# When VectorE makes the low parts of the weights, and where attention's steps lie between the halves of a projection

**Trace summary.** One profiled execution on the slowest core, in us unless ns is written; L12 is line 12 of the kernel. 1 busy time (PEld: TensorE's weight loads), 2 busy tenths in 40 slices (PEclk: granted clock), 3 DMA queues, 4 the chain that ended last, 5 costly groups with the idle time before them and its releaser, 6 DMA issues.

```text
span 1717.1 us, 26934 instructions
## 1 busy us (share of the span) xinstructions
PE 1640.3 (96%) x10312; PEld 1398.2 (81%) x10312; DVE 1276.1 (74%) x2066; ACT 968.9 (56%) x1343; POOL 73.3 (4%) x46
## 2 busy tenths in 40 slices
PE   8988788998999999999999999999998989999997
PEld 3776578998999888888888888788888778788886
DVE  2686666899888899987777766776666787676666
ACT  4555455554455554555555555665556767665556
POOL 0000003532000000000000000000000000000000
PEclk9999898999999999999999999999999999999999
DMA  8643334445655555566656565455544533554552
GB/s 319 248 177 120 100 131 148 148 164 193 195 187 188 179 194 213 191 220 252 219 208 214 193 226 185 166 193 199 191 177 160 196 135 135 184 215 172 196 192 78
DMA packets 53267, 317.86 MB, mean 185 GB/s; under 512 B 5937, under 2 KB 6097, under 8 KB 19218
## 3 DMA queue, kind: packets, MB, share of 16 engines
q1 hardware_dynamic: 51954, 310.08, 51.0%
q0 software_dynamic: 1184, 6.05, 0.9%
HBM read 306.64 MB, written 9.47 MB: 184 GB/s over the span
## 4 chain that ended last, share of the span: by engine, by line
PE 75%; DVE 17%; ACT 5%; issue 1%; DMA 1%; DVEq 0%; ACTq 0%; SPq 0%
PE pb L911 74%; DVE w_lo L1980 4%; DVE ar L1980 4%; ACT ar L1511 2%; DVE ar L1992 2%; ACT w_hi L1511 1%; DVE ar L2136 1%; DVE ar L2342 1%; DVE ar L2339 1%; DMA raw<-in_wall 1%; ACT L1511 1%; DVE ar L2346 1%; DVE sm L2199 0%; DVE ar L1985 0%; ACT HX L1511 0%
## 5 line engine op out<-in xcount | busy, mean ns | idle before, releaser
L1980 DVE TENSOR_TENSOR w_lo<-raw,w_hi 128x1024 fp32r<-128x1024 f32 x471 | 577.3, 1226 | 198.1 <-ACT w_hi L1511 166.6
L1511 ACT ACTIVATE w_hi<-raw 128x1024 fp32r<-128x1024 f32 x498 | 528.7, 1062 | 144.2 <-PE pb L911 103.2
L911 PE MATMUL pb<-HX,w_hi 128*128 128x256 f32 (+1 forms) x2752 | 509.0, 332 | 7.6 <-DVE HX L1980 3.5
L911 PEld LDWEIGHTS pb<-HX,w_hi 128*128 128x128 f32 x2752 | 413.8, 192 | 51.0 <-issue 4.0
L911 PE MATMUL pb<-w_hi,HC 128*128 128x512 f32 (+1 forms) x1648 | 443.9, 391 | 4.4 <-DVE HC L1992 3.3
L911 PEld LDWEIGHTS pb<-w_hi,HC 128*128 128x128 f32 x1648 | 302.3, 188 | 65.2 <-issue 3.8
L1511 ACT ACTIVATE ar<-pb 128x256 f32<-128x256 f32 (+2 forms) x320 | 153.4, 480 | 327.1 <-PE pb L911 221.1
L1980 DVE TENSOR_TENSOR ar<-ar 128x512 bf16<-128x512 bf16 (+7 forms) x494 | 263.3, 568 | 44.9 <-ACT ar L1511 21.3
L911 PE MATMUL pb<-HX,w_lo 128*128 128x256 f32 x1952 | 279.3, 284 | 2.5 <-DVE w_lo L1980 2.2
L911 PEld LDWEIGHTS pb<-HX,w_lo 128*128 128x128 f32 x1952 | 263.9, 192 | 14.5 <-DVE w_lo L1980 3.3
L911 PE MATMUL pb<-w_lo,HC 128*128 128x512 f32 (+1 forms) x824 | 252.9, 388 | 0.0
(11 more groups left out here) (146 smaller groups left out, 688.9 us busy)
## 6 DMA issues: line engine op xcount, KB each, us to landing
raw<-in_wall SPq DMA_DIRECT2D x257, 1024.0 KB, 4.8
ar<-in_wmod SPq DMA_DIRECT2D x24, 512.0 KB, 3.8
act_keep<-ar SPq DMA_DIRECT2D x28, 256.0 KB, 5.6
ar<-act_keep SPq DMA_DIRECT2D x28, 256.0 KB, 5.0
x<-in_wmod SPq DMA_DIRECT2D x8, 512.0 KB, 5.2
ar<-in_bigrows POOLq DMA_DIRECT2D x2, 1024.0 KB, 5.0
ar<-acs_keep POOLq DMA_DIRECT2D x2, 1024.0 KB, 8.8
x<-in_x SPq DMA_DIRECT2D x1, 1024.0 KB, 9.6
```

The source lines that it names most:

```text
L911: return e.matmul(o, l, r, start=start, stop=stop, skip_group_check=True)
L1511: a.did(e.activation(out, in_, func, scale=scale, **kw), sig)
L1980: v.did(e.tensor_tensor(out, a_, b_, op), sig)
```

**Old kernel.**

| | us |
|---|---|
| median of 3 runs | 1717.91 (1717.3 to 1718.87) |
| profiled execution, its time | 1718.86 |
| its span, first to last instruction | 1717.1 |
| mean granted TensorE clock | 0.985 |
| last projection half of the front ends | 211.7 |
| TensorE starts `("out", 0)` | 226.45 |

**Reference program.**

```python
mod = adaln_params(c, w_mod, b_mod); mod_c = adaln_params(c_ctx, w_mod, b_mod)  # silu(c) @ w_mod + b_mod
h = modulate(x, norm1_g, mod[0], mod[1]); hc = modulate(ctx, norm1_g, mod_c[0], mod_c[1])
rq, rk, rv, rg, dq, dk, dv = split(h @ w_in); crq, ..., cdv = split(hc @ w_in)
ret = retention(...)        # 4 heads, both directions, over chunks of the sequence
# differential attention, 4 heads, 2 maps each; q and k: rms_norm, then rotary
s = q @ keys.T * DIFF_D ** -0.5; p = softmax(s); a = p[0] - lam * p[1]; y = a @ vals
x = x + mod[2] * (concat(ret, diff) @ w_out)
```

**Patch.** VectorE's `ahead` gets an argument `late`: at every ("win", n, h) with n >= 1 it stops one half earlier, at ORD[u] + 2. ScalarE's reach stays. Then the steps are placed anew: q transposes ahead of the squares; square, unit 4 and 5 behind ("win", 2, 3) and its evac; k transposes, and with them score 0, one half earlier; from there on one score, weigh and turn behind each half, so that score 7 comes after ("win", 5, 0); the mod blocks from 24 on are spread anew in the same order.

```diff
-    win(2, 0, ("square", 2), ("square", 3), ("unit", 2), ("qturn", 0), ("qturn", 1))
+    win(2, 0, ("qturn", 0), ("qturn", 1), ("square", 2), ("square", 3), ("unit", 2))
     mods(22)
-    win(2, 1, ("rope", 2), ("unit", 3), ("qturn", 2), ("qturn", 3))
+    win(2, 1, ("qturn", 2), ("qturn", 3), ("rope", 2), ("unit", 3))
     mods(23)
-    win(2, 2, ("rope", 3), ("square", 4), ("square", 5))
+    win(2, 2, ("rope", 3))
+    win(2, 3, ("evac", 2), ("square", 4), ("square", 5), ("unit", 4), ("unit", 5))
     mods(24)
-    win(2, 3, ("evac", 2), ("unit", 4))
-    win(3, 0, ("unit", 5))
-    mods(25, 26)
-    win(3, 1, ("kturn", 0), ("kturn", 1))
-    mods(27)
-    win(3, 2, ("kturn", 2), ("kturn", 3), ("score", 0))
-    mods(28)
-    win(3, 3, ("evac", 3), ("score", 1), ("turn", 0))
-    mods(29)
-    steps.extend([("score", 2), ("weigh", 0), ("turn", 1)])
+    win(3, 0, ("kturn", 0), ("kturn", 1))
+    mods(25)
+    win(3, 1, ("kturn", 2), ("kturn", 3), ("score", 0))
+    mods(26)
+    win(3, 2, ("score", 1), ("turn", 0))
+    mods(27, 28)
+    win(3, 3, ("evac", 3), ("score", 2), ("weigh", 0), ("turn", 1))
+    mods(29, 30)
     win(4, 0, ("score", 3), ("weigh", 1), ("turn", 2))
-    mods(30, 31)
-    steps.extend([("score", 4), ("weigh", 2), ("turn", 3)])
-    win(4, 1, ("score", 5), ("weigh", 3), ("turn", 4), ("rope", 4))
-    mods(32, 33)
-    win(4, 2, ("score", 6), ("weigh", 4), ("turn", 5), ("rope", 5))
+    mods(31, 32)
+    win(4, 1, ("score", 4), ("weigh", 2), ("turn", 3), ("rope", 4))
+    mods(33)
+    win(4, 2, ("score", 5), ("weigh", 3), ("turn", 4), ("rope", 5))
     mods(34, 35)
-    win(4, 3, ("evac", 4), ("score", 7), ("weigh", 5), ("turn", 6))
+    win(4, 3, ("evac", 4), ("score", 6), ("weigh", 4), ("turn", 5))
     mods(36, 37)
-    mods(38, 39)
-    steps.extend([("weigh", 6), ("turn", 7), ("rturn", 0)])
-    win(5, 0, ("mask", 0), ("weigh", 7))
-    win(5, 1, ("rturn", 1), ("mask", 1), ("madd", 0))
-    win(5, 2, ("rscore", 0), ("mask", 2), ("dvar", 0), ("madd", 1))
-    win(5, 3, ("added", 1), ("droot", 0), ("rscore", 1), ("evac", 5), ("madd", 2), ("dnorm", 0))
+    win(5, 0, ("score", 7), ("weigh", 5), ("turn", 6))
+    mods(38)
+    win(5, 1, ("weigh", 6), ("turn", 7), ("rturn", 0), ("mask", 0))
+    mods(39)
+    win(5, 2, ("weigh", 7), ("rturn", 1), ("mask", 1), ("madd", 0))
+    win(5, 3, ("rscore", 0), ("mask", 2), ("dvar", 0), ("madd", 1), ("added", 1), ("droot", 0), ("rscore", 1), ("evac", 5),
+        ("madd", 2), ("dnorm", 0))
...
-            def ahead(u, only=False):
+            def ahead(u, only=False, late=0):
...
-                while made < (ORD[u] + 1 if only else REACH[u]):
+                while made < (ORD[u] + 1 if only else REACH[u] - late):
...
-                    ahead(HALF_OF[(name, n, *more)])
+                    ahead(HALF_OF[(name, n, *more)], late=int(n >= 1))
```

**Effect.** The kernel now needs 0.88% less time.

| | median us | runs | ratio to before, 95% interval |
|---|---|---|---|
| before | 1718.2 | 4, 1717.3 to 1718.87 | |
| after | 1703.09 | 4, 1699.81 to 1706.29 | 0.9912 (0.989 to 0.9934) |

What follows compares the result with a forecast made beforehand. Attention was taken as bound by a ring of waits between VectorE and ScalarE (22.4 us for w_hi), no engine full. Out 0 would come 17 us sooner, less 2 for the clock: 15 saved, 1703 us, range 1697 to 1711.

Steps and rivals of the forecast that it cites:

- Before attention: Up to kturn 0: VectorE does two low parts and one mod less, 4.0 us, so kturn 0 at 116.65 instead of 120.66.
- VectorE is full here: Before attention: VectorE has no idle time, so kturn 0 comes when its last unit is done.
- The place called the tightest: Half 12, ("win", 3, 0), before attention: its low part would end at about 107.5 and be wanted at 108.6.
- From kturn 0 to score 0: Start of attention: one half and two turns as before, 8.7 us, so score 0 at 125.4.
- Wait longer, which costs nothing more: TensorE ahead of kturn 0: its wait grows from 1.99 to about 4 to 5 us, at no further cost.
- The 2 us that I took off: Allowance for slow clock after the longer wait before kturn 0 and for worse handoffs: the saving of 17 becomes 15.
- Attention: Steps 0 to 7, each the longer of VectorE's and TensorE's period, sum to 56.9 us; combine 7 ends at 183.4.
- the wait moves: Rival: VectorE waits at combine or maxima instead, attention stays 62.5 us; gain 9.4, 1708.5 us; chance 0.12.
- nothing: Rival: attention takes 62.5 us as now with three extra halves on top; 1716 us, within 2 of before; chance 0.08.
- The rest: Behind combine 7: 10.9 us to the first reading of rscore 0, then 15.2 to out 0 with one owed low part.
- part of the 22.4 us at w_lo lies here too and goes: Between combine 7 and rscore 0: part of VectorE's wait for ScalarE's w_hi vanishes, estimated at 3 us.
- the clock stays low: Rival: TensorE's waits keep its clock low in attention, each half costs 1.3 us more; gain 6.6, 1711.3 us; chance 0.08.

Runs made afterwards that it cites:

- the order alone: New order of steps with late=0, so VectorE reaches as far as in before: 1707.69 us, ratio 0.9941 to before.
- the mods moved back: After, with mod 38 and 39 moved back ahead of (5,0), so that 36 to 39 stand together: 1705.94 us, ratio 0.9931 to before.
- after again: After, run again unchanged on another occasion: 1704.63 us, ratio 0.9918 to before.
- the run with the catching up: After with k transposes behind (3,1), and late=0 at (5,2) so one owed low part is made there: 1695.07 us, ratio 0.9869 to before.
- the one with late=2: After with k transposes behind (3,1), and low parts two halves late from n >= 3: 1701.82 us, ratio 0.9904 to before.

**Why the prediction was right.**

**Before attention: 4.0 us forecast, 2.3 measured.** The step that was off is "up to there VectorE does two low parts and one mod less: 2 x 1.33 + 1.34 = 4.0, so 116.65". One of the two low parts bought nothing (shown above: it lay ahead of a wait that ends at 69.2 by ScalarE's clock, and putting it back leaves kturn 0 where it was). "VectorE is full here" holds from 71 us on, but for 1.4 us at 89, and not for the whole way. Another 0.48 is a wait inside unit 5:

```profile
117.36 0.20 DVE L2003 RECIPROCAL ar<-ar 128x8 f32<-128x8 f32 x1 [0.48 <-DVE ar L1979]
```

It isn't there in the two runs of the new order whose low parts are as early as before in the second and third projection (late=0, and late from n >= 3), nor in the old order with late=1. So it takes both, unit 5 right behind unit 4 and the late low parts; what VectorE waits for isn't shown. 116.65 + 1.33 + 0.48 = 118.46, measured 118.34.

The place called the tightest had no room at all. The low part of half 12 was to end at 107.5 and be wanted at 108.6; it starts at 107.59 and ends at 108.82, and TensorE's load of it waits for it, 0.34 us, the only one from there to out 0 that does:

```profile
107.59 1.23 DVE L1979 TENSOR_TENSOR w_lo<-raw,w_hi 128x1024 fp32r<-128x1024 f32 x1
108.86 0.30 PEld L910 LDWEIGHTS pb<-w_lo,HX 128*128 128x128 f32 x2 [0.34 <-DVE w_lo L1979]
```

**From kturn 0 to score 0: 8.7 forecast, 9.83 measured.** "Wait longer, which costs nothing more" was right of the wait and not of the clock behind it: 5.94 us of idleness, then two turns in 1.97 us (1.55 before) and a half whose first four matmuls take 2.06 and whose second four 1.80. The 2 us that I took off were for this, and it took 1.1 of them here. With the transposes one half later this price is not paid in four profiles of five. Maxima 0 came at 129.33, 2.8 us later than worked out.

**Attention: 56.9 forecast.** From 129.33 to turn 7 at 186.43 it is 57.1. The periods are those of the working: 8.06 three times in a row where TensorE sets it, and VectorE's chain where it does: maxima 5 at 164.98 to maxima 6 at 174.05 is 9.1. Neither "the wait moves" nor "nothing" came: of the rival waits, VectorE's for TensorE's scores is 7.3 us, 5.7 of it ahead of maxima 0.

**The rest: 10.9 and 15.2 forecast.** 186.43 to 196.97 is 10.5, from there to out 0 at 212.30 it is 15.3, with the owed low part in it, which is worth 1.2 to 1.4 by two experiments. The number 3 for "part of the 22.4 us at w_lo lies here too and goes" was an estimate and came out (19.5 less two halves of 2.8 is 13.9, less 3.4 is 10.5), but its reason is only half right. More than half of those 22.4 us lay here, 12.0 of them in three waits:

```profile
197.21 1.22 DVE L1980 TENSOR_TENSOR w_lo<-raw,w_hi 128x1024 fp32r<-128x1024 f32 x1 [4.00 <-ACT w_hi L1511]
...
205.57 1.23 DVE L1980 TENSOR_TENSOR w_lo<-raw,w_hi 128x1024 fp32r<-128x1024 f32 x1 [5.72 <-ACT w_hi L1511]
...
211.25 1.23 DVE L1980 TENSOR_TENSOR w_lo<-raw,w_hi 128x1024 fp32r<-128x1024 f32 x1 [2.28 <-ACT w_hi L1511]
```

With the order alone one of 2.71 us is left, and the way from turn 7 to the first reading of rscore 0 is as short as in after:

```profile
197.94 1.23 DVE L1979 TENSOR_TENSOR w_lo<-raw,w_hi 128x1024 fp32r<-128x1024 f32 x1 [2.71 <-ACT w_hi L1510]
...
202.87 0.69 DVE L1991 SCALAR_TENSOR_TENSOR ar<-pb,ar 128x512 f32<-128x512 f32 x1 [1.53 <-PE pb L910]
```

202.87 - 192.32 is 10.55. So in the new order late is worth nothing here; all that it gives, it gives in attention. In the old order it takes this way from 19.5 to 15.0.

**The clock.** Attention ran at 1.00, not under 0.92: the rival "the clock stays low" failed, since the slow stretch ended within the first half after the wait. It fell again in front of out 0 (2.05 for four matmuls at 212.30, 1.61 in the earlier trace rows), behind a wait of 2.75. The rule of the Trainium skill that spoke for this rival (TensorE: Matmul & The Clock Gate, HAM oscillation) is about recurring gaps that bring the half clock back each time. This trace hardly tests it: from score 0 to turn 7 no gap is longer than 1.24 us, and no slow stretch is there.

**Sum.** 17 at out 0 was worked out, less 2: 15. Measured 14.15 at out 0, 12.6 in the profiled spans, 15.1 by the medians. The mechanism and its stages came as forecast, but 1703 to the tenth is partly luck: the stages before attention gave 2.8 us less than their terms, the 2 taken off for the clock cover most of it though only 1.1 of it was the clock, and the profiled execution, from which the marks come, lies 3.2 above the median.

**What to carry to other kernels.**

When two engines make parts of the same thing in order and one waits for the other, look at what stands in the first one's list between the input and the part: here one half of distance took VectorE out of a ring of exponentials, copy, w_hi and w_lo, for one low part owed at the end. Sum a chain between two engines as periods, the longer of both engines' work for each step, rather than as waits that vanish: that came out to 0.2 us in 57. It says nothing of the clock: behind the waits of 5.94 us (after) and 3.93 us (the mods moved back) TensorE ran slow, and that cost another 1 to 2 us each. An instruction taken away ahead of a wait on another engine was worth nothing: before counting it, read the next bracket down the timeline.

**What the runs showed of the hardware.**

The spread of one kernel goes with the granted clock. The seven runs of the old order with late=1, without any difference in the program: 1704.37 at a mean granted clock of 0.988, 1706.79 at 0.988, 1710.0 at 0.986, 1712.69 at 0.984, 1713.97 at 0.983 and 1715.99 twice at 0.982. The six thousandths between them are 10.3 us of 1714, and the times differ by 11.6. It doesn't hold everywhere: the new order with late=0 ran in 1708.3 us at 0.984 and in 1707.69 at 0.988. Before spread over 4.1 us in the same job.

Nor does the same wait always bring the low clock. At out 0 after again shows four matmuls slow and the new order with late=0 shows them at the full clock, both behind a wait of 2.67; the eight matmuls before had waited 1.93 us in the first and 0.59 in the second:

```profile
212.19 2.04 PE L910 MATMUL pb<-w_hi,HC 128*128 128x512 f32 x4 [2.67 <-DVE HC L1991]
```

```profile
216.79 1.16 PE L910 MATMUL pb<-w_hi,HC 128*128 128x512 f32 x4 [2.67 <-DVE HC L1991]
```

With the k transposes later the waits were the same as well as what came before them, and still the clock differed. From 106.4 to 118.3 us TensorE's rows in the run with the catching up and in the one with late=2 agree within 0.02 us. In the first it goes on at the full clock, as it does in the three others with the transposes there:

```profile
118.31 1.35 PE L991 MATMUL pb<-cols,ar 128*128 128x128 f32 x8 [0.25 <-ACT ar L1510]
120.38 1.13 PE L910 MATMUL pb<-ar 64*128 64x512 f32 x4 [0.72 <-ACT ar L1510]
```

and in the second it doesn't:

```profile
118.31 1.80 PE L991 MATMUL pb<-cols,ar 128*128 128x128 f32 x8 [0.25 <-ACT ar L1510]
120.80 2.08 PE L910 MATMUL pb<-ar 64*128 64x512 f32 x4 [0.69 <-ACT ar L1510]
```

So neither the length of a wait nor the waits of the 12 us before it tell what the clock does behind it; what else decides isn't shown.
